# A two-layer hybrid decoder on one core: the long convolution first in each mixing layer, and memory logits read straight from PSUM

### What is the reference?

```python
h = rms_norm(x, mix_norm_g[i]); u = h @ w_in[i]
u_conv, z, xbc, dt_raw, q, k, v, q_idx, k_idx, w_idx = split(u)

def conformer_conv(u, dw_w, ln_g, ln_b, pw_w):        # 256 channels, 256 tokens
    h = u[..., :D_CONV] * jax.nn.sigmoid(u[..., D_CONV:])
    h = causal_dwconv(h, dw_w)                         # 31 taps
    h = jax.nn.silu(layer_norm(h, ln_g, ln_b))
    return h @ pw_w

def memory_cross_attention(h, m, ...):                 # 4 heads of 64, 256 tokens, 256 memory rows
    q = rms_norm(h @ w_q per head, q_g)
    k = rms_norm(m @ w_k per head, k_g)
    p = softmax(q k^T * 64 ** -0.5)
    return (p @ v) @ w_o
```

### What does the change do?

The convolution's inputs (tiles 8 to 11) become the first products, and their items 2 and 3 the first in `ORDER`. Its 31 taps run on DVE in one piece, ahead of the rotation of the index vectors. Its mean, variance and normalisation move between the index scores, its SiLU beside the other SiLUs of ACT, and its pointwise product ahead of the memory's keys and values. In the memory attention the logits go to `PA` banks; DVE takes the maximum there, and ACT's exponential reads the same banks with the scale as an operand, in place of a scaled copy in SBUF. The pieces below are TensorE's, then ScalarE's from the copy to `hpad` on, then VectorE's from the wait for `A_SIG` on.

```diff
-ORDER = (6, 7, 4, 5, 0, 1, 2, 3) + tuple(range(8, 16))
+ORDER = (2, 3, 6, 7, 4, 5, 0, 1) + tuple(range(8, 16))
...
+            for at in (8, 10):
+                tile_pair(at)
             for item in (6, 7, 4):
                 for tt in range(NT):
                     u_item(item, tt)
+            pe.wait_ge(const_ready, 3)
+            pe.wait_ge(*conv_acc(L, 1))
+            accumulate(v_bank()[:, 0:SEQ], [(ones[:, :], cacc[:, j, :]) for j in range(2)]).then_inc(*v_full.up())
             pe.wait_ge(*rope_ready(L, 1))
             transposes([0, 1, 2, 3], lambda c, tt: U[:, tt, U_QI + c * P:U_QI + (c + 1) * P])
...
             u_item(5, 0)
+            pe.wait_ge(*conv_centred(L, 1))
+            accumulate(a_bank()[:, 0:SEQ], [(ones[:, :], ctmp[:, j, :]) for j in range(2)]).then_inc(*a_full.up())
...
-            for at in (2, 4, 6):
+            for at in (2, 4):
                 tile_pair(at)
...
-            for at in (8, 10):
-                tile_pair(at)
+            tile_pair(6)
...
+            def mem_logits(tt):
+
+                for odd in range(2):
+                    bank = a_bank()
+                    r = slice(HD * odd, HD * odd + HD)
+                    for j in range(2):
+                        last = pe.matmul(bank[:, j * SEQ:(j + 1) * SEQ], mqT[r, j, tt * P:(tt + 1) * P],
+                                         KTm[r, j, :], start=True, stop=True)
+                    last.then_inc(*a_full.up())
...
-            att_logits(0, mqT, KTm, SEQ)
             pe.wait_ge(*a_free(L, q_group))
             turn_queries(1)
-            a_taken()
-            att_logits(1, mqT, KTm, SEQ)
+            qt_group = na[0]
+            mem_logits(0)
+            pe.wait_ge(*a_free(L, qt_group))
+            mem_logits(1)
...
+            copy_group(hpad[:, :, CONV_W - 1:], pair_of(group()))
+            act.activation(ctmp[:, :, :], pair_of(group()), ACT.Sigmoid).then_inc(*a_free.up())
+            nc.scalar.preload_act_table_set(LOG_EXP)
             for item in (6, 7, 4):
...
+            act.wait_ge(*conv_norm(L, 1))
+            act.activation(ctmp[:, :, :], cacc[:, :, :], ACT.Silu).then_inc(*conv_out.up())
             for tt in range(NT):
                 act.activation(Z[:, tt, :], group()[:, :], ACT.Silu).then_inc(*a_free.up())
...
+            def memory_exp(tt):
+
+                act.wait_ge(*att_ready(L, NT + tt + 1))
+                for odd in range(2):
+                    bank = group()
+                    for j in range(2):
+                        h = 2 * j + odd
+                        last = act.activation(prob[:, tt, h, :], bank[:, j * SEQ:(j + 1) * SEQ], ACT.Exp,
+                                              bias=nmx[:, tt, h:h + 1],
+                                              scale=rs[:, 20 + tt * MEM_H + h:21 + tt * MEM_H + h],
+                                              accum_out=psm[:, tt, h:h + 1])
+                    last.then_inc(*a_free.up())
...
+            dve.wait_ge(*a_free(L, A_SIG))
+            step(v.tensor_tensor(hpad[:, :, CONV_W - 1:], hpad[:, :, CONV_W - 1:], ctmp[:, :, :], ALU.mult))
+            for tap in range(CONV_W):
...
             dve.wait_ge(*a_free(L, A_U))
             note(rotate(rt_index, 3 * ATT_H, IDX_H + 1))
...
-            convolve(0, TAPS_FIRST)
...
-            convolve(TAPS_FIRST, CONV_W)
...
+            def memory_max(tt):
+
+                scales = rs[:, 20 + tt * MEM_H:20 + (tt + 1) * MEM_H]
                 dve.wait_ge(*hn_rstd(L, tt + 2))
-                softmax_in(tt, SEQ, None)
+                note(v.tensor_scalar(scales, scales, HD ** -0.5, None, ALU.mult))
+                dve.wait_ge(*a_full(L, A_LOGITS[tt]))
+                for odd in range(2):
+                    bank = PA[(A_LOGITS[tt] - 2 + odd) % 4]
+                    note(v.tensor_reduce(nmx[:, tt, :].rearrange("p (j o) -> p o j", o=2)[:, odd, :],
+                                         bank[:, :].rearrange("p (j s) -> p j s", j=2), AX_X, ALU.max, negate=True))
+                dve.wait_ge(*dve_step(L, dve_step.count(L)))
+                v.tensor_tensor(nmx[:, tt, :], nmx[:, tt, :], scales, ALU.mult).then_inc(*att_ready.up())
```

More of the change, by code:

```diff
@@ L100 @@
     "router_full": 2,
-    "a_full": 67, "a_free": 67, "v_full": 32, "v_free": 32, "dve_step": 170, "act_step": 20,
+    "a_full": 71, "a_free": 71, "v_full": 28, "v_free": 28, "dve_step": 170, "act_step": 20,
     "x_ready": 4, "rstd_ready": 6, "h_ready": 6, "xbc_conv": 4, "xc_ready": 4, "a_ready": 2,
-    "m_ready": 2, "score_used": 8, "att_ready": 4, "exp_ready": 4, "p_ready": 4, "mem_ready": 2,
+    "m_ready": 2, "score_used": 8, "att_ready": 4, "exp_ready": 2, "p_ready": 4, "mem_ready": 2,
     "hn_ss": 3, "hn_rstd": 3, "rope_ready": 2,
@@ L107 @@
 }
-ORDER = (6, 7, 4, 5, 0, 1, 2, 3) + tuple(range(8, 16))
-A_U, A_INDEX, A_QK, A_XBC, A_SIG = 6, (13, 14, 15, 16, 18, 19, 21, 22), 17, (20, 23, 24, 25), 27
-A_SEG, A_KV, A_MQ = 35, 49, (56, 58)
-TAPS_FIRST = 16
+ORDER = (2, 3, 6, 7, 4, 5, 0, 1) + tuple(range(8, 16))
+A_SIG, A_U, A_INDEX, A_QK, A_XBC = 4, 8, (16, 17, 18, 19, 21, 22, 24, 25), 20, (23, 26, 27, 28)
+A_SEG, A_KV, A_MQ, A_LOGITS = 36, 50, (56, 58), (61, 63)
 class Signal:
@@ L566, in pe_layer @@
                 index_scores(1, pair)
-            for at in (2, 4, 6):
+            for at in (2, 4):
                 tile_pair(at)
-            pe.wait_ge(const_ready, 3)
             pe.wait_ge(*a_ready(L, 1))
@@ L646, in pe_layer @@
             last.then_inc(*v_full.up())
[L648 to L651, removed]
-            a_taken()
-            kv0, kv1 = k_tiles(arrived(10), WIDE), k_tiles(arrived(11), P)
-            def mem_kv(tt):
-                bank = a_bank()
-                tokens_by(bank[:, 0:WIDE], MT, kv0, tt)
-                tokens_by(bank[:, WIDE:512], MT, kv1, tt).then_inc(*a_full.up())
[L660 to L664, removed]
             pe.wait_ge(*conv_out(L, 1))
@@ L673, in pe_layer, with mem_kv @@
             released[9] = a_full, na[0]
+            pe.wait_ge(*mem_ready(L, NT))
+            transposes(list(range(KT)), lambda c, tt: H[:, tt, c * P:(c + 1) * P])
+            a_taken()
+            kv0, kv1 = k_tiles(arrived(10), WIDE), k_tiles(arrived(11), P)
+            def mem_kv(tt):
+                bank = a_bank()
+                tokens_by(bank[:, 0:WIDE], MT, kv0, tt)
+                tokens_by(bank[:, WIDE:512], MT, kv1, tt).then_inc(*a_full.up())
+            for tt in range(NT):
+                mem_kv(tt)
+            released[10] = released[11] = a_full, na[0]
             pe.wait_ge(*y_ready(L, 1))
@@ L1164, in act_layer @@
             copy_group(U[:, 0, c0:c0 + width], group()[:, 0:width])
+            bank = group()
+            act.activation(ctmp[:, 0, :], bank[:, 0:SEQ], ACT.Ln, bias=eps[:, :], scale=1.0 / D_CONV) \
+                .then_inc(*a_free.up())
+            act.wait_ge(*a_free(L, na[0]))
+            act.activation(ctmp[:, 0, :], ctmp[:, 0, :], ACT.Exp, scale=-0.5).then_inc(*conv_rstd.up())
             for n in range(4):
@@ L1176, in act_layer @@
                 copy_group(XR[:, at:at + 2, 3:3 + SEQ], pair_of(group()))
-            copy_group(hpad[:, :, CONV_W - 1:], pair_of(group()))
-            act.activation(ctmp[:, :, :], pair_of(group()), ACT.Sigmoid).then_inc(*a_free.up())
             for at in (0, 2):
@@ L1219, in act_layer @@
             copy_group(st[:, :, :], pair_of(group()))
+            copy_group(XC[:, 0:2, :], pair_of(group()))
             take_tiles(MT, KT, lambda k: col("mem_g", k))
@@ L1223, in act_layer @@
             rstd(28, 4, D_SSD // 2, y_rstd)
[L1225 to L1229, removed]
             take_kv(1)
[L1231 to L1234, removed]
             take_tiles(XC[:, 2:6, :], 4, lambda c: col("ssd_g", c))
@@ L1279, in act_layer @@
             round_gu(first_block(L), 0)
+            def memory_exp(tt):
+                act.wait_ge(*att_ready(L, NT + tt + 1))
+                for odd in range(2):
+                    bank = group()
+                    for j in range(2):
[5 more added lines that the diff above has]
+                    last.then_inc(*a_free.up())
             for tt in range(NT):
-                softmax_exp(tt, SEQ, NT + tt + 1)
+                memory_exp(tt)
             for tt in range(NT):
@@ L1444, in softmax_in @@
                     dst = prob[:, tt, :, :].rearrange("p (h o) s -> p o h s", o=2)[:, odd, :, 0:keys]
[L1445 to L1454, removed]
+                    v.scalar_tensor_tensor(out=dst, in0=src, scalar=HD ** -0.5,
+                                           in1=bias[:, 0:keys].unsqueeze(1).to_broadcast([P, 2, keys]),
+                                           op0=ALU.mult, op1=ALU.add).then_inc(*v_free.up())
                 dve.wait_ge(*v_free(L, nv[0]))
@@ L1458, in softmax_out @@
             def softmax_out(tt, keys, ready):
-                dve.wait_ge(*exp_ready(L, ready))
+                if ready is not None:
+                    dve.wait_ge(*exp_ready(L, ready))
```

(46 more changed lines are left out.)

### What did one profiled run look like?

The page is one execution under the profiler, slowest core; times in us unless marked ns, Lnnn a source line. Parts: engine busy times, 40 slices in busy tenths (PEclk is TensorE's granted clock), DMA queues, the critical chain, the costliest instruction groups (busy, mean ns, idle before and its releaser), DMA issues.

```text
span 1507.9 us, 22920 instructions
## 1 busy us (share of the span) xinstructions
PE 1399.8 (93%) x8814; PEld 1190.5 (79%) x8814; DVE 1030.0 (68%) x1543; ACT 854.1 (57%) x1297; POOL 30.8 (2%) x68
## 2 busy tenths in 40 slices
PE   7997878999989988877999999999999999999996
PEld 5785656999976866647988888888888888888885
DVE  1497235454531895145888888888888898888887
ACT  2224234434431152253777777777777877777775
POOL 1000000000000000000000000000000000000000
PEclk9997998999999997986999999999999999999998
DMA  9441322354653340503898998989989989899893
GB/s 383 170 150 70 126 84 88 126 198 179 221 198 126 126 154 0 204 20 125 315 380 335 375 392 308 367 351 363 386 322 367 410 293 378 343 367 391 314 367 139
DMA packets 37422, 377.43 MB, mean 250 GB/s; under 512 B 4560, under 2 KB 4832, under 8 KB 7680
## 3 DMA queue, kind: packets, MB, share of 16 engines
q1 hardware_dynamic: 33696, 365.97, 62.6%
q0 software_dynamic: 2416, 8.54, 2.3%
q10 hardware_dynamic: 1264, 2.29, 0.5%
HBM read 371.53 MB, written 5.24 MB: 250 GB/s over the span
## 4 chain that ended last, share of the span: by engine, by line
PE 86%; ACT 6%; DVE 4%; issue 2%; DMA 1%; ACTq 0%; POOLq 0%; DVEq 0%; POOL 0%
PE PA L470 16%; PE PA L765 13%; PE PA L767 13%; PE PA L766 13%; PE PA L792 6%; PE PA L788 6%; PE PA L789 6%; PE PV L470 4%; ACT FB_R L1067 2%; DVE cacc L1626 2%; ACT HT L1067 1%; PE PV L630 1%; PE PV L883 1%; PE PV L789 1%; PE PV L792 1%
## 5 line engine op out<-in xcount | busy, mean ns | idle before, releaser
L1468 DVE TENSOR_TENSOR W_R<-W,FB_R 128x2048 fp32r<-128x2048 f32 (+1 forms) x399 | 699.5, 1755 | 128.8 <-ACT FB_R L1067 128.2
L1067 ACT ACTIVATE FB_R<-W 128x2048 fp32r<-128x2048 f32 (+1 forms) x399 | 591.1, 1481 | 7.3 <-PE PV L792 7.3
L765 PE MATMUL PA<-FB_R,HT_R 128*96 128x256 f32 x1408 | 404.8, 288 | 2.9 <-DVE HT_R L1468 2.9
L767 PE MATMUL PA<-FB_R,HT_R 128*96 128x256 f32 x1408 | 394.9, 280 | 0.0
L766 PE MATMUL PA<-W_R,HT_R 128*96 128x256 f32 x1408 | 394.4, 280 | 0.0
L765 PEld LDWEIGHTS PA<-FB_R,HT_R 128*96 128x96 f32 x1408 | 228.4, 162 | 13.7 <-issue 3.0
L766 PEld LDWEIGHTS PA<-W_R,HT_R 128*96 128x96 f32 x1408 | 228.3, 162 | 10.6
L767 PEld LDWEIGHTS PA<-FB_R,HT_R 128*96 128x96 f32 x1408 | 227.8, 162 | 0.0
L788 PE MATMUL PA<-FB_R,U_R 128*96 128x512 f32 (+1 forms) x396 | 156.5, 395 | 8.1 <-ACT U_R L1067 8.1
L470 PE MATMUL PA<-W,HT 128*128 128x384 f32 (+3 forms) x576 | 150.7, 421 | 9.9 <-ACT HT L1067 7.6
L789 PE MATMUL PA<-W_R,U_R 128*96 128x512 f32 (+1 forms) x396 | 155.2, 392 | 0.0
(11 more groups left out here) (301 smaller groups left out, 1459.9 us busy)
## 6 DMA issues: line engine op xcount, KB each, us to landing
W<-wffn_dram SPq DMA_DIRECT2D x200, 1536.0 KB, 8.7
W<-wmix_dram SPq DMA_DIRECT2D x32, 1536.0 KB, 6.9
H<-mem_dram ACTq DMA_DIRECT2D x2, 1024.0 KB, 4.9
X<-x_dram SPq DMA_DIRECT2D x2, 512.0 KB, 4.4
normed_rows<-H POOLq DMA_DIRECT2D x1, 1024.0 KB, 10.9
out_dram<-X POOLq DMA_DIRECT2D x1, 1024.0 KB, 12.6
H<-normed_rows,next_tok POOLq DMA_INDIRECT x8, 11.2
out_dram<-Z,this_tok POOLq DMA_INDIRECT x8, 8.7
```

The lines of the kernel that those rows point to most:

```text
L765: pe.matmul(dst, a_high, b_high, start=start, stop=False, skip_group_check=True)
L767: return pe.matmul(dst, a_low, b_high, start=False, stop=stop, skip_group_check=True)
L1067: return act.activation(dst, src, ACT.Copy, scale=scale)
L1468: return v.tensor_tensor(dst, whole, high, ALU.subtract)
```

### How fast was the old version?

| what | us |
|---|---|
| time, median of 3 | 1507.14 |
| the profiled execution's own time | 1509.79 |
| its span | 1507.9 |
| PE busy | 1399.8 (93%) |
| DVE busy | 1030.0 (68%) |
| ACT busy | 854.1 (57%) |

### What was predicted before the run?

PE sets the pace until about 120 us, then DVE. Minus 5.3, minus 4, plus 3, plus 8, plus 1.5: plus 3.5 a layer; memory minus 1.5 to 2; two layers plus 3 to 4: 1511 us, range 1499 to 1524.

### What happened to the run time?

Change in run time: +0.32%.

| kernel | median us | lowest to highest | runs | ratio to before, 95% interval |
|---|---|---|---|---|
| before | 1508.51 | 1506.26 to 1510.40 | 11 | |
| after | 1513.15 | 1508.80 to 1518.16 | 11 | 1.0032 [1.0019, 1.0046] |

The kernel became slower by 0.3%, some 4.6 us. Its ratio, taken as all the others are from the mean times (1510.5 and 1508.5), is 1.0015 [0.9994, 1.0036], which does not exclude equal times. The execution whose trace is shown next took 1508.93 us, with a span of 1506.8: it is one of the fastest, and the experiments show what the slower ones add.

A forecast was written before the change was run, and what follows sets the result against it.

The forecast's parts named there:

- the largest term: Before z_half: z loads wait for slot 0, held by item 2 until near 104 us; 8 us of PE idle a layer.
- The convolution off the path: Mixing layers: the convolution's second half leaves the chain, minus 5.3 us of PE's wait for DVE and minus 4 a layer.
- The 4 us: Mixing layers: about 4 us of waiting for the convolution's SiLU and its 1.28 us table load leave the chain.
- The stall before the index transposes: PE reaches its index transposes at 42.80 plus 7 us; rotation ends near 53 us, so it stalls 3 us a layer.
- The clock: First matmuls behind DVE's wait ran at half speed; the low clock moves to z_half, about plus 1.5 us a layer.
- The way to the other side: The 8 us idle costs no clock, PE keeps 2.4 GHz up to the memory products: some 6 us a layer back, near 1499.
- The memory attention: Memory attention: maxima from PSUM replace the scaled copy of 1.66 us for each tile, minus 1.5 to 2 us.

### Why was the prediction right in its time and where a step missed?

**The main cause.** The time rose because the early convolution put an item that is read last into slot 0. Item 2 holds two tiles of the convolution's inputs and two of the state-space inputs. It is done with only when tiles 6 and 7 are made, at 102.3 us; SyncE issues loads in order, so the z weights and all the later ones wait for that. TensorE stood for 9.2 us in front of z in layer 0 and 9.4 in layer 1. With only the order of the items changed so that this hold is gone, the kernel took 1494.5 us, 0.9% less than before, where with the hold it took 1513.2 to 1513.9. With only the hold put into the kernel before, that one took 1531.4 us in place of 1508.7. So the change without the hold is worth some 14 us, part of which is a clock that can now stay up (below). The hold costs some 19 us against the other order, which itself begins layer 0's first product 5.2 us later, and 22.7 us where it is put in alone. It was forecast as the largest term, 8 us of idle a layer for a measured 9.2 and 9.4, and the cause was named.

**The convolution off the path.** It was forecast that TensorE's wait of 5.3 us for DVE, and some 4 us around the convolution's SiLU, would go. The waits went: the trace before has 5.3 us for DVE and 2.7 us for the SiLU, the trace after has neither. The 4 us were too much. Behind z's logits lies a sparse stretch, in which TensorE works in short pieces on the sparse attention and the state-space group, and behind that 32 matmuls of 64 columns, which had waited for DVE. From these to the output projection, an execution of the kernel after in which they ran at the lower clock (1515.89 us), as they did before, takes 34.6 us in place of 39.0. Of these 4.4 us, 1.9 are the products for mean and variance, which now stand ahead of z and make it that much later; 2.5 us are gained.

**The stall before the index transposes: the step that missed.** The forecast had TensorE arrive there at 42.80 plus 7 us for the moved products and stall 3 us until the rotation was done. The two pairs of tiles moved ahead are 64 matmuls, not 32: they took 15.78 us, at a granted clock of 0.89, where 7 us is the time of one pair at full clock. TensorE arrived at about 56.4 and waited 0.7 us, in both layers. The term of 3 us a layer was too large by 2.3.

**The clock.** It was forecast that the low clock would move to z and cost about 1.5 us more a layer. It did go to z: 9.35 us in place of 7.11 in layer 0, plus 2.2, and 8.85 in layer 1, plus 1.7. But the matmuls behind the sparse stretch, at the lower clock in both layers of the trace before, were free to go either way. In the execution of 1505 us the 32 matmuls of 64 columns took 3.71 us in both layers, in that of 1516 us 7.02. From the products just ahead of them to the end of the memory's first copies, the stretch took 12.9 us at 2.4 GHz (144.64 to 157.52 in the execution of 1508.93 us) and 20.2 us mostly at 1.2 GHz (144.88 to 165.05, granted clock 0.60), 7.3 us apart for each layer. This makes most of the spread of 1501 to 1518 us, where the kernel before has 1504 to 1511. The mean granted clock of all 21 timed executions goes with it: 0.970 in the three at 1501 to 1505 us, 0.963 to 0.966 in the four at 1507.7 to 1510.8, 0.959 or 0.960 in the fourteen at 1512.9 and above. In the six cases on record with a wait of 4.4 to 5.3 us for DVE right ahead of these matmuls they were slow every time, in the ten without it five times. So it looks as if the change gives them the chance of the full clock by taking that wait away; what in an execution decides it was not tried.

The clock also varies where a layer begins: layer 0's first 64 matmuls took 15.78 us in two traces of the kernel after and 16.85 in the third. The Trainium skill, "TensorE: Matmul & The Clock Gate", Part 1, "What's actually happening", says that the clock follows how busy TensorE has recently been and that the number of slow matmuls at a kernel's start varies between runs of the same kernel; these traces agree.

**The way to the other side** that was named, no clock lost around z and 1499 us, came in part: z lost 1.7 to 2.4 us in both layers of all three traces of the kernel (8.78 to 9.47 us for its first 32 matmuls, 7.11 before), but the fastest execution took 1501.13 us; the traced one of 1505.04 us kept the full clock for the 32 matmuls behind the sparse stretch in both layers.

**The memory attention.** Forecast at minus 1.5 to 2 us a layer, it brought about 1.1: alone it took the kernel from 1508.66 to 1506.38 us (0.8 to 2.3 us a layer by the interval). The copy of 1.66 us left the chain, and the maxima from PSUM take 1.29 us where the maximum from SBUF took 1.22. But DVE now waits 0.7 us for logits that TensorE makes later, and ACT's exponentials take 0.56 to 0.59 us each from PSUM where they took 0.49 to 0.51 from SBUF. From the end of ACT's copy ahead of the last logits to the end of the first tile's normalisation the chain has 7.0 us in place of 7.9. The forecast counted the DVE time saved and not what the chain keeps.

**The sum.** The forecast's own terms, minus 5.3 and 4, plus 3, 8 and 1.5, add to plus 3.2 us a layer and not 3.5, and to plus 1.2 to 1.7 with the memory's. The execution of 1515.89 us can be set against the traced one before (1509.79), as both ran slowly behind the sparse stretch in both layers. In layer 0, z began 11.5 us later after the layer's first product (9.1 of idle, 0.7 of stall, 1.9 of moved mean and variance products, less 0.2), and its products took 1.9 longer. The way from there to the 32 matmuls was 4.4 shorter, that to the output projection 4.4, and that to the feed-forward part 1.5: plus 3.1 us. Layer 1 gives plus 3.3 (263.8 us from its first transpose to its first feed-forward product, 260.5 before), and the whole execution is 6.1 us longer. The fourteen executions with a mean granted clock of 0.959 or 0.960, like this one, have a median of 1514.7 us, 6.2 above before. The forecast of plus 3 to 4 us for both layers was near the median's 4.6 partly by luck. The stall was taken 2.3 us a layer too large; against that, the hold was about 1.2 too small, the gain around the SiLU 1.5 and that of DVE's wait 0.9 too large, the clock at z 0.4 too small. These errors cancel in part, and executions at the full clock, which the sum did not have, pull the median down.

### What carries over to other kernels?

When the order of products changes, follow the buffers as well as the data: write down for each slot when its last read comes, and which load waits for it, above all where loads are issued in order, since one late slot then holds every load behind it. An item with tiles of two uses is free only after the later use. Moving work off a saturated engine can pay as reckoned and still be lost to such a hold, and the way to see it is a stretch in which TensorE is idle, its clock falls and the DMA engines are busy throughout (a share of 0.98 to 1.00 here). When two kernels are compared, look also at whether both have the same clock in the same stretch: here one stretch at the other clock weighs 7.3 us, more than the difference of 4.6 us between the medians.

### What did the runs show of the hardware?

The loads for which z waited were not slow: 396 to 427 GB/s in the wait, the first of them landing in 6.2 us and the second 3.8 us later. The granted clock fell to 0.50 within the wait of 9.2 us. The unexpected thing is that one kernel can fall to either clock in the same place: behind the same sparse stretch (short products between waits of 0.7 to 2.1 us) the same 32 matmuls took 3.71 or 7.02 us, with the same waits ahead of them. The two executions furthest apart in this, 1505.04 and 1515.89 us, differ by 10.9 us, less than twice 7.3: the faster one lost some clock elsewhere in layer 0, its first 64 matmuls taking 16.85 us against 15.78 and the 64 of the memory's keys and values, behind the sparse stretch, 15.87 against 14.17.
